# Half of six value projections made before the second modulation halves

**Profile.** The page is one execution under the profiler, slowest core; times in us unless marked ns, Lnnn a source line. Parts: engine busy times, 40 slices in busy tenths (PEclk is TensorE's granted clock), DMA queues, the critical chain, the costliest instruction groups (busy, mean ns, idle before and its releaser), DMA issues.

```text
span 258.5 us, 5128 instructions; the slowest of 8 cores (254.1 to 258.5 us)
## 1 busy us (share of the span) xinstructions
PE 210.0 (81%) x1646; PEld 113.6 (44%) x1646; DVE 160.3 (62%) x331; ACT 136.1 (53%) x235; POOL 86.7 (34%) x112
## 2 busy tenths in 40 slices
PE   0006188989999999999989999999998999998840
PEld 0003144446544645445435455465444455654410
DVE  0010813377719422577579886978578888878795
ACT  0036020387838126528448554583668688778532
POOL 7930000000000006332356497797355234233100
PEclk9999569799999999999999999999999999999995
DMA  5999999999999401991110573999999942045404
GB/s 133 180 184 163 163 170 242 241 175 314 172 208 163 74 35 15 159 159 39 41 43 0 112 136 56 238 234 168 219 187 144 153 113 85 18 158 203 192 3 164
DMA packets 18362, 36.56 MB, mean 141 GB/s; under 512 B 3933, under 2 KB 5152, under 8 KB 18336
## 3 DMA queue, kind: packets, MB, share of 16 engines
q0 software_dynamic: 12448, 21.52, 50.2%
q1 hardware_dynamic: 5616, 13.66, 17.5%
q10 hardware_dynamic: 272, 1.05, 1.8%
HBM read 47.26 MB, written 5.77 MB: 205 GB/s over the span
## 4 chain that ended last, share of the span: by engine, by line
PE 56%; DMA 16%; DVE 13%; issue 7%; POOL 4%; ACT 3%; DVEq 0%; ACTq 0%; POOLq 0%
PE psb L507 52%; DMA arena<-wmod 16%; DVE arena L999 3%; PE psb L768 3%; DVE arena L1137 1%; DVE arena L1232 1%; POOL arena L1302 1%; ACT arena L826 1%; DVE arena L1249 1%; POOL arena L1373 1%; POOL arena L1371 1%; DVE arena L1285 1%; DVE arena L1263 1%; PE psb L717 1%; POOL arena L1356 1%
## 5 line engine op out<-in xcount | busy, mean ns | idle before, releaser
L507 PE MATMUL psb<-arena 128*128 128x512 bf16 (+8 forms) x1310 | 192.5, 305 | 37.9 <-ACT arena L810 20.6
L507 PEld LDWEIGHTS psb<-arena 128*128 128x128 bf16 (+3 forms) x1310 | 95.3, 98 | 128.9 <-issue 61.4
L955 ACT ACTIVATE arena<-psb 128x1024 bf16<-128x1024 f32 x32 | 31.4, 1021 | 6.5 <-PE psb L507 6.4
L1336 POOL MEMSET arena<- 128x1024 bf16 x3 | 2.7, 951 | 81.5 <-PE psb L507 81.5
L999 DVE TENSOR_TENSOR arena<-arena 128x512 f32<-128x512 f32 (+1 forms) x32 | 15.3, 550 | 13.4 <-ACT arena L819 13.4
L826 ACT ACTIVATE arena<-arena 128x256 bf16<-128x256 f32 (+1 forms) x21 | 12.8, 681 | 20.7 <-DVE arena L1022 19.2
L1363 POOL TENSOR_TENSOR arena<-arena 128x512 f32<-128x512 f32 x12 | 15.8, 1330 | 11.6 <-DVE arena L1129 11.6
L1347 POOL TENSOR_TENSOR arena<-arena 128x512 bf16<-128x512 f32 (+1 forms) x12 | 13.2, 1109 | 18.5 <-DVE arena L1115 18.5
L768 PE MATMUL psb<-arena 128*128 128x129 bf16 x256 | 18.2, 220 | 1.3 <-ACT arena L955 1.3
L768 PEld LDWEIGHTS psb<-arena 128*128 128x128 bf16 x256 | 15.1, 98 | 5.6 <-issue 4.0
L1373 POOL TENSOR_TENSOR arena<-arena 128x4 f32<-128x4 f32 x13 | 13.6, 1047 | 1.9
(11 more groups left out here) (112 smaller groups left out, 243.9 us busy)
## 6 DMA issues: line engine op xcount, KB each, us to landing
arena<-wmod POOLq DMA_DIRECT2D x6, 1024.0 KB, 22.6
arena<-win POOLq DMA_DIRECT2D x6, 1024.0 KB, 32.3
arena<-xtm SPq DMA_DIRECT2D x6, 512.0 KB, 4.0
arena<-xT POOLq DMA_DIRECT2D x4, 512.0 KB, 44.0
arena<-xT POOLq DMA_DIRECT2D x2, 1024.0 KB, 56.3
arena<-wout POOLq DMA_DIRECT2D x2, 1024.0 KB, 11.0
yp<-arena SPq DMA_DIRECT2D x4, 512.0 KB, 3.6
arena<-wab POOLq DMA_DIRECT2D x2, 544.0 KB, 36.4
```

The lines of the kernel that those rows point to most:

```text
L507: return nc.tensor.matmul(out, lhsT=lhsT, rhs=rhs, start=start, stop=stop)
L955: a.activation(out=E[n % 4], in_=psb2(it), func=AF.Exp, scale=SCALE_ATT).then_inc(EV[it][0], 1)
```

**Timings so far.**

| what | value |
|---|---|
| median of 3 runs | 258.95 us |
| the profiled execution, its own time | 259.59 us |
| its span (slowest core, core 1) | 258.5 us |
| PE busy | 210.0 us (81%) |
| DVE / ACT / POOL busy | 160.3 / 136.1 / 86.7 us |
| the chain that ended last | PE 56%, DMA 16%, DVE 13%, issue 7% |
| longest piece of that chain | DMA of the modulation weights, 16% |

**Reference program.**

```python
sh, sc, gt = adaln_params(c, w_mod[l], b_mod[l])          # silu(c) @ w_mod + b_mod, split in three
h = rmsnorm(xs, norm_gain[l]) * (1.0 + sc[:, None, :]) + sh[:, None, :]
gq, gk, gv, g_f, g_b, dq, dk, dv, gate = project(h, w_in[l], w_gla_alpha[l], b_gla_alpha[l])   # one h @ w_in
```

**Modification.**

- The items `vh` 0 to 5 contract chunks 0 to 3 of the value tiles 0 to 5 ahead of `md` 1. Their sums are copied to `vpart` by ScalarE and VectorE in turn.
- `gv` 0 to 5 contract only chunks 4 to 7; VectorE adds `vpart` and writes the result for all six (before, ScalarE copied the odd ones).
- Block 1's statistics, normalised x and chunks 0 to 3 of its `h` come ahead of `md` 1. Its chunks 4 to 7 follow those of block 0.
- The load queue: x of block 1 and half of the value weights now stand ahead of modulation loads 1 and 3; the other half of the value weights stands behind the second key half, ahead of block 2.
- The order of the other items is kept.

```diff
-        ("sq", 0), ("st", 0), ("rs", 0), ("xn", 0), ("md", 0), ("md", 2), ("mt", 0), ("h", 0, 0), ("kh",), ("md", 1), ("wu", 0), ("md", 3),
-        ("wu", 1), ("mt", 1), ("h", 0, 1), ("sq", 1), ("wu", 2), ("st", 1), ("rs", 1), ("xn", 1), ("h", 1, 2), ("gq", 0, 0), ("ab", 0), ("gq", 1, 0),
-        ("ab", 1), ("sq", 2), ("ab", 2), ("ab", 3), ("ab", 4), ("tr", 0), ("gq", 0, 1), ("st", 2), ("rs", 2), ("xn", 2), ("ab", 5), ("h", 2, 2),
-        ("tr", 1), ("lr", 0), ("tr", 2), ("gq", 1, 1), ("lr", 1), ("gv", 0), ("ab", 6), ("lr", 2), ("tr", 3), ("tr", 4), ("sq", 3), ("gv", 1),
-        ("ab", 7), ("gv", 2), ("gv", 3), ("st", 3), ("rs", 3), ("gv", 4), ("gv", 5), ("xn", 3), ("h", 3, 2), ("lr", 3), ("gv", 6), ("gv", 7),
-        ("gv", 8), ("dq", 0), ("ab", 8), ("ab", 9), ("tr", 5), ("rx", "q", 0, 1), ("ab", 10), ("gv", 9), ("gv", 10), ("ab", 11), ("gv", 11),
+        ("sq", 0), ("st", 0), ("rs", 0), ("xn", 0), ("md", 0), ("md", 2), ("mt", 0), ("h", 0, 0), ("kh",), ("sq", 1), ("st", 1), ("rs", 1),
+        ("xn", 1), ("h", 1, 0), ("vh", 0), ("vh", 1), ("vh", 2), ("vh", 3), ("vh", 4), ("vh", 5), ("md", 1), ("wu", 0), ("md", 3), ("wu", 1),
+        ("mt", 1), ("h", 0, 1), ("h", 1, 1), ("wu", 2), ("gq", 0, 0), ("ab", 0), ("gq", 1, 0), ("ab", 1), ("sq", 2), ("ab", 2), ("ab", 3), ("ab", 4),
+        ("tr", 0), ("gq", 0, 1), ("st", 2), ("rs", 2), ("xn", 2), ("ab", 5), ("h", 2, 2), ("tr", 1), ("lr", 0), ("tr", 2), ("gq", 1, 1), ("lr", 1),
+        ("gv", 0), ("ab", 6), ("lr", 2), ("tr", 3), ("tr", 4), ("sq", 3), ("gv", 1), ("ab", 7), ("gv", 2), ("gv", 3), ("st", 3), ("rs", 3),
+        ("gv", 4), ("gv", 5), ("xn", 3), ("h", 3, 2), ("lr", 3), ("gv", 6), ("gv", 7), ("gv", 8), ("dq", 0), ("ab", 8), ("ab", 9), ("tr", 5),
...
+    if k == "gv" and it[1] < 6:
+        return "D"
-    if k in ("ab", "gv", "gq", "tr", "dp"):
+    if k in ("ab", "gv", "gq", "tr", "dp", "vh"):
         return "A" if it[1] % 2 else "D"
...
+                elif k == "vh":
+                    P.wait_ge(sem("d_vh"), 16)
+                    for kc in range(4):
+                        h_chunk(P, it[1] * 128, 128, kc)
+                        ins = mm(psb(it), hT[it[1] // 4][:, kc, (it[1] % 4) * 128:(it[1] % 4 + 1) * 128], wbuf[0][:, kc, :], kc == 0, kc == 3)
+                    ins.then_inc(MM[it][0], 1)
+                elif k == "gv" and it[1] < 6:
+
+                    P.wait_ge(sem("d_w0"), 16)
+                    for kc in range(4, 8):
+                        h_chunk(P, it[1] * 128, 128, kc)
+                        ins = mm(psb(it), hT[it[1] // 4][:, kc, (it[1] % 4) * 128:(it[1] % 4 + 1) * 128], wbuf[0][:, kc, :], kc == 4, kc == 7)
+                    ins.then_inc(MM[it][0], 1)
...
+                elif k == "vh" and mine:
+                    a.copy(out=vpart[it[1]], in_=psb(it)).then_inc(EV[it][0], 1)
...
+                elif k == "vh" and mine:
+                    v.tensor_copy(out=vpart[it[1]], in_=psb(it)).then_inc(EV[it][0], 1)
+                elif k == "gv" and it[1] < 6:
+                    V.wait_ge(*EV[("vh", it[1])])
+                    v.tensor_tensor(out=gv_tm[it[1]], in0=psb(it), in1=vpart[it[1]], op=ALU.add).then_inc(EV[it][0], 1)
...
+                if i == 0:
+                    buf, src = buf[:, 4:8, :], src[2:4]
...
             load_keys(0)
+            load_x(p, 1, 0)
+            load_x(p, 1, 1)
+            vh = wbuf[0][:, 0:4, :].rearrange("p (a b) n -> p a (b n)", b=2)
+            p.dma_start(out=vh, in_=win_d[0, 0:2].rearrange("a p n -> p a n")).then_inc(sem("d_vh"), 16)
             load_mod(1)
             load_mod(3)
-            load_x(p, 1, 0)
-            load_x(p, 1, 1)
             load_keys(1)
+            load_weights(0)
             p.dma_start(out=constb[:, C_ID:C_ID + 128], in_=const_d[:, C_ID:C_ID + 128]).then_inc(sem("d_id"), 16)
             load_x(p, 2, 0)
             load_x(p, 2, 1)
-            load_weights(0)
             load_x(p, 3, 0)
```

More of the change, by code:

```diff
@@ L132 @@
 NBANKS = {"wu": 1, "st": 1, "gr": 1, "md": 1, "gq": 1, "ab": 1, "tr": 1, "lr": 1, "gv": 1, "dq": 2, "rr": 1, "dk": 2, "dp": 1,
-          "dv": 1, "G": 1, "gz": 1, "gw": 1, "gc": 1, "gd": 1, "od": 1, "gA": 2, "oA": 2, "ga": 2, "go": 2, "ot": 1, "qk": 2, "av": 2, "op": 2, "oq": 2}
+          "dv": 1, "G": 1, "gz": 1, "gw": 1, "gc": 1, "gd": 1, "od": 1, "gA": 2, "oA": 2, "ga": 2, "go": 2, "ot": 1, "qk": 2, "av": 2, "op": 2, "oq": 2, "vh": 1}
 def build_program():
@@ L394, in build_program @@
         khat = [t.take([128, 512], BF16) for _ in range(9)]
+        t = again(z8, 17 * 1024)
+        vpart = [t.take([128, 512], F32) for _ in range(4)]
+        t = again(z7, 16 * 1024)
+        vpart += [t.take([128, 512], F32) for _ in range(2)]
         t = again(z8)
@@ L421, in build_program @@
         H_PART = [range(4), range(4, 8), range(8)]
+        H_COUNT, H_TOTAL = {}, {"hA": 0, "hD": 0}
+        for it in ORDER:
+            if it[0] == "h":
+                for name, mine in (("hA", H_ACT), ("hD", H_DVE)):
+                    for kc in [c_ for c_ in mine[it[1]] if c_ in H_PART[it[2]]]:
+                        H_TOTAL[name] += 1
+                        H_COUNT[it[1], kc] = (name, H_TOTAL[name])
         def h_chunk(e, t0, nt, kc):
@@ L425, in h_chunk @@
                 if u0 < t0 + nt and t0 < u0 + un:
-                    name, mine = ("hA", H_ACT) if kc in H_ACT[b] else ("hD", H_DVE)
-                    e.wait_ge(sem(name), sum(len(c_) for c_ in mine[:b]) + mine[b].index(kc) + 1)
+                    e.wait_ge(sem(H_COUNT[b, kc][0]), H_COUNT[b, kc][1])
         def h_done(e, blk):
-            e.wait_ge(sem("hA"), sum(len(c_) for c_ in H_ACT[:blk + 1]))
-            e.wait_ge(sem("hD"), sum(len(c_) for c_ in H_DVE[:blk + 1]))
+            for name in ("hA", "hD"):
+                e.wait_ge(sem(name), max(n for (b, kc), (s_, n) in H_COUNT.items() if b <= blk and s_ == name))
         OWN = [(0, 512), (512, 256)]
@@ L588, in pe @@
                     ins.then_inc(MM[it][0], 1)
+                elif k == "vh":
[10 more added lines that the diff above has]
+                    ins.then_inc(MM[it][0], 1)
                 elif k in ("gv", "dv", "G"):
+                    if k == "gv":
+                        P.wait_ge(sem("d_vh"), 16)
                     c0 = {"gv": 512, "dv": 2080}.get(k) or 2592 + it[1] * 512
@@ L1031, in dve @@
                                         op0=ALU.mult, op1=ALU.add).then_inc(sem("hD"), 1)
-                    if it == ("h", 0, 0):
+                    if it == ("h", 1, 1):
                         V.wait_ge(*MM[("md", 1)])
```

**After the run.** Change in run time: +1.9%.

The changed kernel took 263.65 us (median of 4 runs, 263.28 to 264.23) against 258.67 us before (median of 4): 5.0 us more, ratio 1.0192 with a 95% interval of 1.0159 to 1.0225. The profiled execution took 263.28 us with a span of 262.2 us on its slowest core, core 2. The profiled execution before was 0.9 us over its own median, so between the two traces only 3.7 us are to be found (258.5 to 262.2 us), between the medians 5.0.

What follows compares the result with a forecast made beforehand. The prediction took the kernel, where the change acts, as bound first by the load queue, then by TensorE. Block 2's delay of +3.7 us less 2.5 us regained left +1.2 us: 260.2 us, between 256.8 and 262.8.

Steps and rivals of the forecast that it cites:

- The loads make the last modulation weights about 6 us later: Load queue: block 1 and half the value weights load ahead, so modulation 3 lands at 51.6 us, not 45.4.
- The second key halves start 3.0 us late, when their load is there: Second key halves on TensorE: their load lands at 55.0 us, against a start at 51.97 before, so 3.0 us late.
- 24 matmuls move into idle time, at 0.208 us each: TensorE before the second modulation halves: half of gv 0 to 5 moves there, taking 5.0 us out of the dense stretch.
- Block 2's statistics come 3.7 us late: Block 2, loaded behind the other value weights, lands at 61.3 us; squares and sums end near 64.1 instead of 60.39.
- 2.5 us come back until block 3, and from there nothing: Halved gv 1 to 3 return 2.5 us before block 3's statistics; gv 4 and 5 save little, as gv 8 waits.
- The way to a faster kernel: Block 2 doesn't hold TensorE, block 3's chain fits: 5.0 us saved against 3.0, 256.9 us; faster by over 0.5%: chance 0.25.
- +1.2 us: Whole kernel: net loss left from block 2's statistics 3.7 us late, less 2.5 us regained before block 3's statistics.

**Why the prediction was wrong.**

The prediction was 260.2 us (256.8 to 262.8); the time is 263.65 us. The direction was right, the size outside the range.

**The main cause** is the load order. Block 1 and half of the value weights, about 1.6 MB as written, now go through the queue ahead of the last modulation weights, which landed at 48.6 instead of 43.05 us (median of the cores). That order alone, with no work moved, makes the kernel take 264.94 us beside 258.18, 6.8 us more. The work moved ahead was to pay for it. It paid only a quarter: the whole change still costs 5.0 us (ratio 1.0192, against 1.0250 for the loads alone). It pays so little because in TensorE's fixed order the value halves, a wait for a copy, and 20 spare matmuls (their result is never used) stand ahead of the matmuls on those very weights. Without the spares the changed kernel took 260.32 us (ratio 1.0083); with the spares kept but the wait cut, by putting four value halves ahead of block 1's normalisation and copying all six on ScalarE, it took 260.34 us (1.0076).

Point by point:

- *The loads make the last modulation weights about 6 us later.* Right in size: 5.5 us. The predicted landing, 51.6 us, was reckoned from one late core; it was 48.6 us.
- *The second key halves start 3.0 us late, when their load is there.* This step failed. It let the load set the start and took TensorE as free by then. That load landed only 1.6 us later than before (51.5 against 49.9 us, medians of the cores), not at 55.0 us, and no core waited for it. In the trace the last modulation weights lay ready at 48.6 us and the add that completes the second modulation halves came at 56.59 us on the profiled core, because TensorE still had the value halves and the 20 spares to do. Over the cores that add is 10.2 us late. In the kernel before the spares ended as the load came, so they looked free; behind 24 more matmuls they no longer were.
- *24 matmuls move into idle time, at 0.208 us each.* This step failed too: there was little idle time. In the kernel before, TensorE waited 1.57 us for the modulation load on core 1 and at most 0.54 us on the others, since the 20 spare matmuls stood there, and the change kept them. The moved matmuls brought a wait of their own, 3.29 us for a copy from PSUM that stood behind block 1's normalisation on VectorE, and on the profiled core the first of those that followed it ran at half the clock, 0.42 us apart; on three of the eight cores the clock stayed full.
- *Block 2's statistics come 3.7 us late.* The term took block 2's load as what holds its statistics up, and was mis-sized by what the steps above left out: its normalised x came 6.8 us late, and in the changed kernel no core waited for that load. That block 2 is late as a load too is seen only where TensorE's queue is shortened: without the spares VectorE waited for it on four of the eight cores (0.47 to 2.39 us), without the spares and the copy wait on all eight (0.70 to 3.00 us).
- *2.5 us come back until block 3, and from there nothing.* Right in size: 6.8 us late at block 2, 4.2 at block 3, and 3.7 us between the spans.
- *The way to a faster kernel: 256.9 us if block 2 does not hold TensorE up.* It did not come about in any kernel that was run. Without the spares and without the copy wait it took 260.48 us: TensorE then waited 2.74 us for the modulation load on core 0, and 50 to 55 us ran at a granted clock of 0.50.

So +1.2 us was the sum of +3.7 and -2.5; with 6.8 in the first term it would have been +4.3, near the 5.0 measured. How the 0.8% that stays without the spares divides between the late loads, block 2, the additions that VectorE took over and the clock was not separated.

**What to carry to other kernels.**

Before work is moved into a wait for a load, ask two things: what must be loaded ahead for it, and what it stands ahead of. Here the input of the moved work delayed the very load whose wait it was to fill, and on an engine with a fixed order the moved items delayed its users once more. Filler that is free because it ends as a load lands is no longer free when real work is put ahead of it: measure it anew in the new order, and with a control in the old one.

**What the runs showed of the hardware.**

The spare matmuls are worth time though nobody reads their result. Left out of the kernel before, where TensorE would only wait for a load (5.15 us on core 1), the granted clock from 45 to 50 us was 0.62 on that core and below 1.00 on all eight, against one of eight with the spares, and the kernel took 260.46 us beside 257.78, 1.1% more. How much of the 1.1% that stretch costs is not shown: block 3's normalised x came at 75.17 us without the spares and at 75.13 with them. With the new loads alone and no spares, a wait of 5.34 us was followed by 0.50 from 50 to 55 us, the lower level of 1.2 GHz against 2.4 GHz. In the changed kernel matmuls of 512 columns after the 3.29 us wait started 0.42 us apart on core 2; on cores 1, 5 and 6 they took 0.21 us each, at a granted clock of 1.00, after the same wait, so the length of the wait alone does not decide it. The Trainium skill, page "TensorE: Matmul & The Clock Gate", section "What's actually happening", puts it so: "the default state is throttled, and activity releases the throttle", with 1.2 and 2.4 GHz as the two states. The traces agree, with 0.50 as the lowest granted clock that they show in a stretch and the doubled distance of the matmuls.

The same edit, 20 matmuls fewer, thus cost 1.1% in one order and won 1.1% (1.0192 to 1.0083) in another.
